# Gate projections by direction, and the output gate's factor formed on GpSimd

### Which function is being tuned?

```python
def hgrn2_branch(zq, zf_fwd, zf_bwd, zi, zog, lb, norm_g, s0_fwd, s0_bwd):
    def gate(zf, lbd):
        f = lbd + (1.0 - lbd) * jax.nn.sigmoid(zf.astype(jnp.float32))
        return heads(jnp.log(f)), heads(1.0 - f)
    ...
    o_f, S_f = hgrn2_scan(q, k_f, v, logf_f, s0_fwd)
    o_b, S_b = hgrn2_scan(flip(q), flip(k_b), flip(v), flip(logf_b), s0_bwd)
    o = o_f + flip(o_b)
    o = o * lax.rsqrt(jnp.mean(o * o, axis=-1, keepdims=True) + EPS)
    o = o * norm_g.astype(jnp.float32).reshape(N_HEADS_A, HEAD_A)
    o = o.reshape(B, T, D_A) * jax.nn.silu(zog.astype(jnp.float32))
    ...
# in trunk_layer
merged = jax.nn.sigmoid(zga) * (o_a @ w_branch_a) + jax.nn.sigmoid(zgb) * (o_b @ w_branch_b)
x = x + gate1 * (merged @ w_out)
```

### What was edited?

The list is written anew for the heads. The gate projections of the next head are done one direction at a time: those of direction 0 ahead of this head's outputs, those of direction 1 between the following scores. The norm's sums (`nm`) move behind the next head's scores, both scans (`gs`) ahead of the first update (`u`), and the gate and pooling projections are placed anew. The output gate is formed otherwise: GpSimd multiplies the SiLU gate by the weight and then by the inverse root, in f32 (`ow`), and VectorE's `on` becomes one pass, the output in PSUM times that factor. The semaphore `v_on` goes, `p_ow` comes, and the waits follow.

```diff
--- before.py
+++ after.py
@@ -117,36 +117,39 @@
     order += [("rm", 1), ("pf", 0, 2), ("pq", 0, 2), ("rm", 2), ("xn", 2), ("ada", 0), ("ada", 1), ("hb",), ("ev", 0), ("mod", 0, 0)]
     order += [("ev", 1), ("gl", 0), ("eq", 0), ("eq", 1), ("mod", 0, 1)]
     v = [("v", i) for i in range(NT)]
-    order += v[0:4] + [("gs", 0, 0)] + v[4:8] + [("mod", 0, 2), ("ex", 0, 0)] + v[8:]
-    order += [("gs", 0, 1), ("kq", 0, 0), ("ex", 0, 1), ("kq", 0, 1), ("zog", 0)]
+    order += v[0:4] + [("gs", 0, 0)] + v[4:5] + [("ex", 0, 0)] + v[5:8] + [("mod", 0, 2)] + v[8:]
+    order += [("gs", 0, 1), ("ex", 0, 1), ("ada", 4), ("zog", 0), ("kq", 0, 0)]
     zp = [("zp", i) for i in range(NT)]
     p1 = [[("p1", g, tg) for tg in range(3)] for g in range(4)]
     p2 = [[("p2", g, tg) for tg in range(3)] for g in range(4)]
-    late = [[[("zog", 1)], [("zog", 2)], zp[0:1], zp[1:2]], [[("zog", 3)], zp[2:4], zp[4:5], []], [zp[5:6], zp[6:7], zp[7:8], zp[8:9]]]
+    gate = [[[[("pg", nx, tg, dr), ("sg", nx, tg, dr)] for tg in range(3)] for dr in range(2)] for nx in range(4)]
+    fill = [[], zp[1:3], zp[5:7]]
+    rest = [[[], [("zog", 3)], zp[0:1]], [zp[3:4], zp[4:5], []], [zp[7:8], zp[8:9], []]]
+    order += gate[1][0][0] + gate[1][0][1] + gate[1][0][2] + [("kq", 0, 1)]
     for hh in range(3):
         nx = hh + 1
-        on = [[("on", hh - 1, tg)] if hh >= 1 else [] for tg in range(3)]
-        order += [("tr", hh, 0, 0), ("tr", hh, 0, 1)] + on[0]
-        for tg in ((0, 1, 2) if hh == 0 else (2,)):
-            order += [("pg", nx, tg, 0), ("sg", nx, tg, 0), ("pg", nx, tg, 1), ("sg", nx, tg, 1)]
-        order += [("gl", nx)] + ([("ada", 4)] if hh == 0 else [])
-        order += [("sc", hh, 0, 0), ("sc", hh, 1, 0), ("pq", nx, 0), ("sc", hh, 2, 0), ("tr", hh, 1, 0)] + late[hh][0] + [("tr", hh, 1, 1)]
-        order += [("sc", hh, 0, 1), ("pq", nx, 1), ("sc", hh, 1, 1), ("sc", hh, 2, 1), ("gs", nx, 0), ("pq", nx, 2), ("ada", 5 + 2 * hh)]
-        order += [("u", hh, 0, 0), ("u", hh, 0, 1), ("st", hh, 0), ("ex", nx, 0)] + late[hh][1]
-        order += [("gs", nx, 1), ("u", hh, 1, 0), ("u", hh, 1, 1), ("st", hh, 1)] + on[1]
-        order += late[hh][2] + [("ex", nx, 1)] + late[hh][3]
-        order += [("u", hh, 2, 0), ("u", hh, 2, 1), ("st", hh, 2)] + on[2] + [("kq", nx, 0)]
-        order += [(kind, nx + 1, 0, dr) for dr in range(2) for kind in ("pg", "sg")] if hh < 2 else []
-        order += [("ada", 6 + 2 * hh), ("kq", nx, 1), ("end", hh)] + [("po", hh, tg) for tg in range(3)]
-        order += [("nm", hh, 0), ("nm", hh, 1), ("pg", nx + 1, 1, 0) if hh < 2 else zp[9], ("nm", hh, 2)]
-        order += [("sg", nx + 1, 1, 0), ("pg", nx + 1, 1, 1), ("sg", nx + 1, 1, 1)] if hh < 2 else []
+        order += [("tr", hh, 0, 0), ("tr", hh, 0, 1), ("sc", hh, 0, 0), ("sc", hh, 1, 0)] + gate[nx][1][0] + gate[nx][1][1]
+        order += [("sc", hh, 2, 0), ("tr", hh, 1, 0)] + gate[nx][1][2] + [("gl", nx), ("tr", hh, 1, 1), ("sc", hh, 0, 1), ("ada", 5 + 2 * hh)]
+        order += [("sc", hh, 1, 1), ("sc", hh, 2, 1)]
+        if hh == 0:
+            order += [("pq", nx, 0), ("gs", nx, 0), ("pq", nx, 1), ("pq", nx, 2), ("zog", 1), ("gs", nx, 1), ("zog", 2)]
+            order += [("ex", nx, 0), ("u", hh, 0, 0), ("u", hh, 0, 1), ("st", hh, 0), ("ex", nx, 1)]
+        else:
+            order += [("nm", hh - 1, 0), ("nm", hh - 1, 1), ("pq", nx, 0), ("gs", nx, 0), ("pq", nx, 1), ("nm", hh - 1, 2), ("pq", nx, 2)]
+            order += [("ow", hh - 1, 0), ("ow", hh - 1, 1), ("ex", nx, 0), ("gs", nx, 1)] + fill[hh]
+            order += [("u", hh, 0, 0), ("u", hh, 0, 1), ("st", hh, 0), ("ex", nx, 1), ("on", hh - 1, 0), ("ow", hh - 1, 2)]
+        order += rest[hh][0] + [("u", hh, 1, 0), ("u", hh, 1, 1), ("st", hh, 1), ("ada", 6 + 2 * hh)] + ([("on", hh - 1, 1)] if hh >= 1 else [])
+        order += rest[hh][1] + [("u", hh, 2, 0), ("u", hh, 2, 1), ("st", hh, 2)] + ([("on", hh - 1, 2)] if hh >= 1 else []) + rest[hh][2]
+        order += [("kq", nx, 0)] + (gate[nx + 1][0][0] + gate[nx + 1][0][1] + gate[nx + 1][0][2] if hh < 2 else [])
+        order += [("po", hh, tg) for tg in range(3)] + [("kq", nx, 1), ("end", hh)]
+    order += [("nm", 2, 0), ("nm", 2, 1), zp[9], ("nm", 2, 2), ("ow", 2, 0), ("ow", 2, 1)]
     order += [("mg", 0, 0), ("tr", 3, 0, 0), ("tr", 3, 0, 1), ("on", 2, 0), ("mg", 0, 1), ("sc", 3, 0, 0), ("sc", 3, 1, 0)]
     order += [("mg", 0, 2), ("sc", 3, 2, 0), ("tr", 3, 1, 0), ("ada", 11), p1[0][0], ("tr", 3, 1, 1), ("sc", 3, 0, 1)] + p1[0][1:3]
-    order += [("sc", 3, 1, 1), ("sc", 3, 2, 1), ("pm", 0), ("u", 3, 0, 0), ("u", 3, 0, 1), ("st", 3, 0), ("on", 2, 1)] + p2[0] + p1[1]
+    order += [("sc", 3, 1, 1), ("sc", 3, 2, 1), ("pm", 0), ("u", 3, 0, 0), ("u", 3, 0, 1), ("st", 3, 0), ("on", 2, 1), ("ow", 2, 2)] + p2[0] + p1[1]
     order += [("u", 3, 1, 0), ("u", 3, 1, 1), ("pm", 1), ("st", 3, 1), ("on", 2, 2), ("mg", 1, 0), ("u", 3, 2, 0), ("u", 3, 2, 1)]
     order += [("st", 3, 2)] + p2[1] + [("mg", 1, 1), ("end", 3)]
-    order += [("po", 3, tg) for tg in range(3)] + p1[2] + [("pm", 2), ("mg", 1, 2)] + p2[2] + [("nm", 3, 0), ("nm", 3, 1)]
-    order += p1[3][0:2] + [("nm", 3, 2), p1[3][2], ("on", 3, 0), ("on", 3, 1), ("pm", 3), ("on", 3, 2)] + p2[3]
+    order += [("po", 3, tg) for tg in range(3)] + p1[2] + [("pm", 2), ("nm", 3, 0), ("nm", 3, 1)] + p2[2]
+    order += p1[3][0:2] + [("nm", 3, 2), p1[3][2], ("mg", 1, 2), ("ow", 3, 0), ("ow", 3, 1), ("on", 3, 0), ("ow", 3, 2), ("pm", 3), ("on", 3, 1), ("on", 3, 2)] + p2[3]
     for n_ in range(8):
         for tg in (range(3) if n_ < 7 else MID):
             if n_ >= 2:
@@ -366,11 +369,11 @@
         v_g, v_rm, v_sh, a_hb, a_g = [sem(s) for s in ("v_g", "v_rm", "v_sh", "a_hb", "a_g")]
         v_set, v_lbd, v_om, v_mod, v_G, v_nt = [sem("v_" + s) for s in ("set", "lbd", "om", "mod", "G", "nt")]
         v_ti, v_bb, v_kd, v_qq, v_kt, v_S, v_kn = [sem("v_" + s) for s in ("ti", "bb", "kd", "qq", "kt", "S", "kn")]
-        v_sc, v_on, v_oa, v_pm, v_m, v_mg, v_act, v_res, v_fin = [
-            sem("v_" + s) for s in ("sc", "on", "oa", "pm", "m", "mg", "act", "res", "fin")]
+        v_sc, v_oa, v_pm, v_m, v_mg, v_act, v_res, v_fin = [
+            sem("v_" + s) for s in ("sc", "oa", "pm", "m", "mg", "act", "res", "fin")]
 
         p_z, p_sb, p_end = [sem("p_" + s) for s in ("z", "sb", "end")]
-        p_ss = sem("p_ss")
+        p_ss, p_ow = sem("p_ss"), sem("p_ow")
         p_lm, p_h1, p_mc = [sem("p_" + s) for s in ("lm", "h1", "mc")]
 
 
@@ -395,7 +398,7 @@
                 "ada": ((v_mod, n),), "v": ((a_v, n),), "rms": ((a_rs, 2 * n - 1),), "hb": ((a_hb, 1),), "rb": ((a_rs, 6 + 2 * n - 1),),
                 "zog": tuple((a_zog, 3 * n - 2 + s) for s in range(3)),
                 "pg": ((a_sg, 6 + n),), "pq": ((a_q, n),), "sc": ((v_sc, n),),
-                "po": ((v_on, n),), "nm": ((a_ors, 2 * n - 1),),
+                "po": ((v_oa, n),), "nm": ((a_ors, 2 * n - 1),),
                 "p1": ((v_pm, n),), "p2": ((a_ob, n),),
                 "mg": ((a_gate, 2 * n - 1), (a_gate, 2 * n)), "mb": ((v_m, 2 * n - 1), (v_m, 2 * n)), "zp": ((a_zp, n),),
                 "wo": ((v_res, n),), "fo": ((v_res, 24 + n),), "ff": ((a_ff, n), (v_act, n)),
@@ -810,7 +813,7 @@
                         li = dr * 4 + hh
                         if hh >= 1:
                             act.wait_ge(v_kd, 2 * (hh - 1) + dr + 1)
-                        act.wait_ge(a_sg, 6 * hh + 5 + dr)
+                        act.wait_ge(a_sg, 5 + dr if hh == 0 else 6 * hh + 3 + 3 * dr)
                         act.activation(LFt[:, dr, 8:8 + T], SGt[:, dr, :], AF.Ln, bias=lbc[:, li:li + 1],
                                        scale=omlb[:, li:li + 1]).then_inc(a_lf, 1)
                 elif kind == "pq" and it[1] > 0:
@@ -853,7 +856,7 @@
                     t0, n, g = TGS[tg]
                     act.wait_ge(t_full, full(it, 0))
                     if hh >= 1:
-                        act.wait_ge(v_on, N[("on", hh - 1, tg)])
+                        act.wait_ge(p_ow, 2 * N[("on", hh - 1, tg)])
                     act.activation(rstd[:, t0:t0 + n], ps_of(it, 0)[:, 0:n], AF.Ln, bias=EPS,
                                    scale=1.0 / 128).then_inc(a_ors, 1)
                     act.wait_ge(a_ors, 2 * N[it] - 1)
@@ -1070,16 +1073,10 @@
                 elif kind == "on":
                     _, hh, tg = it
                     t0, n, g = TGS[tg]
-                    r = N[it] % 2
-                    dve.wait_ge(a_ors, 2 * N[("nm", hh, tg)])
-                    if N[it] > 2:
-                        dve.wait_ge(v_oa, N[it] - 2)
-                    dve.tensor_tensor(ntmp[:, r, 0:n], ps_of(("po", hh, tg), 0)[:, 0:n], rstd[:, t0:t0 + n],
-                                      ALU.mult).then_inc(v_on, 1)
-                    dve.wait_ge(v_on, N[it])
-                    dve.wait_ge(a_zog, 3 * hh + tg + 1)
-                    dve.scalar_tensor_tensor(oaT[:, hh, t0:t0 + n], ntmp[:, r, 0:n], hng[:, hh:hh + 1],
```

(17 more changed lines are left out.)

### What did one profiled run look like?

The page is one execution under the profiler, slowest core; times in us unless marked ns, Lnnn a source line. Parts: engine busy times, 40 slices in busy tenths (PEclk is TensorE's granted clock), DMA queues, the critical chain, the costliest instruction groups (busy, mean ns, idle before and its releaser), DMA issues.

```text
span 680.4 us, 11987 instructions; the slowest of 8 cores (674.3 to 680.4 us)
## 1 busy us (share of the span) xinstructions
PE 598.7 (88%) x3851; PEld 332.7 (49%) x3911; DVE 302.1 (44%) x537; ACT 251.9 (37%) x407; POOL 147.4 (22%) x219
## 2 busy tenths in 40 slices
PE   0484997896879788999999999999999999999994
PEld 0242464463536553555564544555555555444473
DVE  1297737559486827434356741222222221112343
ACT  2364675775845261222226841111111111112111
POOL 1010215817558330000024500000000000121210
PEclk9996999898987997999999999999999999999998
DMA  8999976453567832982540635555553321000213
GB/s 180 218 196 167 185 126 112 87 150 62 142 109 140 213 135 36 254 206 48 93 93 1 107 61 97 101 103 102 101 107 63 67 38 21 1 0 9 116 59 127
DMA packets 18076, 72.02 MB, mean 106 GB/s; under 512 B 2400, under 2 KB 7648, under 8 KB 13024
## 3 DMA queue, kind: packets, MB, share of 16 engines
q0 software_dynamic: 7440, 44.70, 37.6%
q1 hardware_dynamic: 10576, 26.55, 12.1%
HBM read 108.07 MB, written 7.86 MB: 170 GB/s over the span
## 4 chain that ended last, share of the span: by engine, by line
PE 76%; DMA 10%; DVE 6%; issue 5%; ACT 2%; POOL 0%; DVEq 0%; POOLq 0%; ACTq 0%; SPq 0%
PE ps L483 44%; PE ps L701 13%; DMA first<-w_ada 8%; PE ps L677 5%; PE ps L686 4%; PE ps L544 3%; DMA xT<-x 2%; PE ps L552 1%; DVE xT L1131 1%; PE ps L497 1%; DVE ntmp L983 1%; DVE hT L972 1%; PE ps L579 1%; PE ps L652 1%; DVE kT L1014 0%
## 5 line engine op out<-in xcount | busy, mean ns | idle before, releaser
L483 PE MATMUL ps<-hT,ring 128*128 128x512 bf16 (+1 forms) x1691 | 318.2, 345 | 11.5 <-ACT hT L745 3.9
L483 PEld LDWEIGHTS ps<-hT,ring 128*128 128x128 bf16 x1728 | 168.0, 98 | 151.3 <-issue 14.6
L1123 DVE TENSOR_TENSOR actT<-ps,silt 128x512 bf16<-128x512 f32 (+1 forms) x66 | 39.8, 602 | 140.8 <-PE ps L483 139.3
L890 ACT ACTIVATE silt<-ps 128x512 f32<-128x512 f32 (+1 forms) x66 | 34.6, 525 | 144.1 <-PE ps L483 144.1
L701 PE MATMUL ps<-actT,fow 128*128 128x512 bf16 (+1 forms) x390 | 71.9, 343 | 0.3
L1115 DVE SCALAR_TENSOR_TENSOR xT<-ps,modT,xT 128x512 f32<-128x512 f32 (+1 forms) x48 | 31.3, 660 | 75.2 <-PE ps L701 65.7
L739 ACT ACTIVATE sqb<-xT 128x512 bf16<-128x512 f32 (+1 forms) x48 | 26.7, 558 | 94.5 <-DVE xT L1115 93.2
L701 PEld LDWEIGHTS ps<-actT,fow 128*128 128x128 bf16 x396 | 38.8, 98 | 32.7
L1140 POOL DMA_DIRECT2D ring<-wffin x11 | 5.9, 536 | 142.2 <-PE ps L483 129.7
L686 PE MATMUL ps<-mergedT,ring 128*128 128x512 bf16 (+1 forms) x189 | 35.3, 343 | 0.2
L497 PE MATMUL ps<-scT,first 128*128 128x2 bf16 x384 | 11.9, 165 | 26.1 <-DMA first<-w_ada 26.1
(11 more groups left out here) (142 smaller groups left out, 736.7 us busy)
## 6 DMA issues: line engine op xcount, KB each, us to landing
first<-w_ada POOLq DMA_DIRECT2D x12, 1024.0 KB, 12.1
ring<-wffin POOLq DMA_DIRECT2D x11, 1024.0 KB, 9.6
xT<-x SPq DMA_DIRECT2D x8, 1024.0 KB, 11.4
ring<-w_mrg POOLq DMA_DIRECT2D x8, 768.0 KB, 10.3
fow<-wffout POOLq DMA_DIRECT2D x6, 704.0 KB, 12.6
y<-xT SPq DMA_DIRECT2D x8, 512.0 KB, 2.8
ring<-w_head POOLq DMA_DIRECT2D x4, 768.0 KB, 16.4
st<-Xb SPq DMA_DIRECT2D x8, 320.0 KB, 3.8
```

The lines of the kernel that those rows point to most:

```text
L483: ins = pe.matmul(pt[:, 0:n], w[:, kc, :], hT[:, kc, t0:t0 + n], start=kc == 0, stop=kc == KC - 1)
L890: act.activation(silt[:, N[it] % 2, 0:n], ps_of(of, 0)[:, 0:n], AF.Silu, bias=0.0, scale=1.0).then_inc(a_ff, 1)
L1123: dve.tensor_tensor(actT[:, j, t0:t0 + n], ps_of(of, 1)[:, 0:n], silt[:, N[it] % 2, 0:n], ALU.mult).then_inc(v_act, 1)
```

### What were the times without the change?

| what | us |
|---|---|
| time, median of 3 runs (lowest to highest) | 683.96 (683.62 to 684.43) |
| time of the profiled execution | 681.93 |
| span of its slowest core | 680.4 |
| TensorE matmuls busy | 598.7 (88%) |
| VectorE busy | 302.1 (44%) |
| ScalarE busy | 251.9 (37%) |
| GpSimd busy | 147.4 (22%) |

### Did it help?

New time over old: 1.0285, so slower.

| what | before | after |
|---|---|---|
| time, median (lowest to highest), us | 684.19 (683.62 to 684.91) | 703.44 (703.32 to 704.74) |
| ratio, with 95% interval | 1 | 1.0285 (1.0272 to 1.0298) |
| time of the profiled execution, us | 681.93 | 704.74 |
| span of its slowest core, us | 680.4 | 703.2 |
| TensorE matmuls busy, us | 598.7 | 604.9 |

What follows compares the result with a forecast made beforehand. The prediction took TensorE (88% busy) to bound the kernel. It summed 14 us gained and 5 us given back to net 9 us off 684: 675 us, 664 to 686 us in 8 of 10 cases.

Steps and rivals of the forecast that it cites:

- The old waits go, 14 us back: In the stage of the four heads, the new order removes TensorE waits, 6 us of them for state updates: 14 us together.
- VectorE loses twelve passes, which costs or brings nothing beyond that: On VectorE, twelve passes of 693 ns go; the sum already has them, since they only hurt through its order.
- A pair of factor passes takes 2.2 to 3.8 us: On GpSimd, a pair of added passes on 512 columns was estimated at 2.2 to 3.8 us, a head at 5 to 10.
- 5 us are given back: GpSimd's factors ahead of its state scaling delay each middle head 1 us, and 3 us behind the last head: 5 us.
- The strongest way to the other side, GpSimd as the chain, 692 us: Factors of 10 us a head delay every head's output matmuls 5 to 6 us, 22 us against 14 gained: 692 us.
- the 19% given to slower: For the whole kernel, the chance given to a time slower by over 0.2%: 0.19.

### Why was the prediction wrong?

The main cause of the 2.85%: the output matmuls wait for states that GpSimd scales, 25.0 us in the new kernel against 0.8 before, because the new kernel delays that scaling in two ways, worth 2.0% and 1.4%. With both taken away (no factor, weight and gate left out, and the key and query passes made to wait for the scaling) it took 0.9952 of the time before. So the rest of the change brought some 0.5%, in a kernel that does a little less arithmetic.

The time from the start of one head's squares to that of the next shows where the cost lies (us, one execution of each kernel, its slowest core; "wait added" means that VectorE's keys wait for the scaling):

| stretch ending at the squares of | before | new order, old arithmetic | new kernel | new kernel, wait added | no factor, wait added |
|---|---|---|---|---|---|
| second head | 41.7 | 35.8 | 43.5 | 40.1 | 35.2 |
| third head | 35.4 | 35.2 | 46.5 | 42.6 | 34.6 |
| fourth head | 35.1 | 34.6 | 34.1 | 34.7 | 34.0 |
| from there to the end | 437.1 | 436.6 | 437.9 | 437.9 | 437.9 |

**The factors stand in front of it in GpSimd's queue.** Taking them out, with VectorE's keys made to wait in both kernels, moved the ratio from 1.0149 to 0.9952, 13.5 us of 684, and TensorE's wait for scaled states from 12.7 to 2.7 us. In the second head of the new kernel the scaling began at 166.2 us where VectorE's first state came at 163.4; in the third it was 212.7 against 207.2. In the second head that is again the hold of one engine by the other: VectorE's two scans made the first pair of factor passes 5.1 us longer (4.14 and 3.82 us for 1.56 and 1.28), and without it, by these rows, the scaling could have begun ahead of the first state. That is an estimate; no kernel separated the scans' hold from the factors' own length. In the third head the factors sat behind a weight load:

```profile
203.99 0.57 POOL L1137 DMA_DIRECT2D ring<-w_mrg  x1 [4.55 <-PE ps L486]
204.60 3.06 POOL L1207 TENSOR_SCALAR ntmp<-oaT,cols 128x512 f32<-128x512 bf16 x1
```

That load waits for a query projection (L486), which the new order puts ahead of the factors. VectorE, in turn, waited 2.30 and 4.94 us for the third tile's factor ahead of the keys.

**VectorE's key and query passes hold the scaling.** These four passes of 1.5 us read two operands from SBUF; seven scaling passes that otherwise took 3.0 us took 8.4 beside them in two heads. With one wait that lets the scaling finish first the ratio went from 1.0285 to 1.0149, 9.3 us. The added wait shows this, and it holds without any factor too (1.0079 to 0.9952). The hold itself didn't go: it fell on GpSimd's ten closing passes (10.92 us for 5.83), for which no output matmul waits.

Point by point:

- *The old waits go, 14 us back.* The waits did go: for state updates from 10.8 to 2.9 us (6 us forecast), for squares, sigmoid and gate copy altogether. But the step from waits to time failed. With the new order alone and the old arithmetic the kernel took 0.9992 (0.9972 to 1.0011) of the time before: new waits of 6.6 us for key transposes, 2.7 us for scores, 3.1 us for scaled states and 3.5 us for the copy of the pooled branch took their place. All the waits of TensorE that the profile lists from 80 to 300 us went from 30.4 to 26.7 us only. The second head became 5.9 us shorter, but the first head's squares began 6.9 us later, in part because projections of later items had been moved ahead of them. The sum counted what the old order waited for, and not what the new one would.
- *VectorE loses twelve passes, which costs or brings nothing beyond that.* Wrong: in this order it costs. With one pass and no factor at all the kernel took 1.0079 of the time before, 0.9% more than with two passes. The second pass had put the key and query passes behind most of GpSimd's last scaling by chance: without it they began 0.35 us ahead, and two scaling passes took 6.08 us in place of 1.17. With the wait added the single pass did bring a little, 0.9952 against 0.9992.
- *A pair of factor passes takes 2.2 to 3.8 us.* Right when unheld: 1.56 and 1.28 us on 512 columns. Beside the scans of the second head it was 4.14 and 3.82 us, twice the upper end, and the new order places the pair just there.
- *5 us are given back.* This is the term that failed most. It had 1 us of delay in each middle head and 3 us behind the last; the factors cost 13.5 us. With the added wait in both kernels, the stretches of the table grew by 4.9 and 8.0 us with factors in the middle heads and by 0.7 us in the last, and behind it nothing was lost (437.9 us both). And the sum had no term at all for VectorE's keys holding the scaling, which cost 9.3 us more.
- *The strongest way to the other side, GpSimd as the chain, 692 us.* This is what happened, through the output matmuls as said. Its sizes were not: it had 22 us of delay in four heads against 14 us gained, where the factors cost 13.5 us, nearly all in two heads, and some 3 us were gained. That the new kernel with the added wait took 693.2 us, close to its 692, is luck. It lacked the hold by VectorE's keys, and with it the time was 703. It deserved more than the 19% given to slower.
- TensorE's clock adds to the long waits. Behind the wait of 9.0 us the output matmuls took 0.31 us each, in the kernel before 0.22. In the 16 us that it waited in the third head the granted clock was 0.64, between its levels of 1.2 and 2.4 GHz, and 0.65 in the 8 us of work behind it, then 1.00 (core 0, stretches 213 to 229, 229 to 237, 237 to 245 us; TensorE's busy time stands behind the length):

```profile
213.00:229.00 16.00, 0.21 (x4) 0.04 (x1) 7.47 (x11) 2.32 (x4) 15.71 (x23) 0.64 0.14 36
229.00:237.00 8.00, 7.56 (x52) 5.64 (x54) 0.00 (x0) 4.38 (x9) 7.59 (x12) 0.65 0.97 154
237.00:245.00 8.00, 7.95 (x63) 4.59 (x63) 2.37 (x5) 4.28 (x8) 5.60 (x6) 1.00 0.98 238
```

On core 0 TensorE was busy for 604.9 us over the span, with the same work as in the 599.8 us before. How much of the 19 us the clock makes is not separated.

The arithmetic itself isn't slow in every place. In the old order, with the factors placed right behind the norm's sums, where they ran unheld and TensorE waited only 1.2 us for scaled states, the kernel took 1.0046 (1.0031 to 1.0061) of the time before. How a new order with the factors placed there as well would do was not tried.

### What carries over to other kernels?

Before work goes to an engine at 22%, ask what stands behind it in that engine's queue at that place, what its queue waits for ahead of it, and what the engines beside it do to it; the share of busy time answers none of these. A wait that a new order removes is no gain until one has walked the new order for the waits that it makes. And a pass that is taken away also brings forward what comes behind it: here a single wait, which lets VectorE start its key and query passes only when GpSimd has scaled the last state, gave back 1.4%. Such a hold is not removed by that, only moved; so put it where nothing waits for the engine that is held.

### What did the runs show of the hardware?

- GpSimd didn't get in between two passes of VectorE that both read two operands in SBUF, only at the short copy between two such pairs. In the kernel with no factor, beside such a train from 167.53 to 173.7 us (copy at 170.52), two scaling passes ended at 170.99 and 173.96 and took 6.08 us together; beside an idle VectorE two took 0.87 us. In the new kernel two of seven took 3.07 and 3.15 us, the first ending at 176.08 with the copy at 175.85. In the kernel with the new order alone the first of GpSimd's ten closing passes took 2.98 us where ten unheld take 5.81. So a GpSimd pass of 0.45 to 0.6 us was held through two of VectorE's passes in a row.
- VectorE's state updates (L1071), which read one operand from SBUF and one from PSUM, did not hold it: beside them seven scaling passes took 3.04 us, and 3.01 us where VectorE was nearly idle.
- On GpSimd the pass with one tensor operand, bf16 in and f32 out with a scalar per partition, was the longer one: 1.56 us on 512 columns and 0.92 on 256, against 1.28 and 0.73 for the f32 pass with two tensors.
